# A decoder layer on eight cores: loads and norm steps in another order, FFN weights in half-megabyte pieces, the residual by a diagonal on TensorE

### What is the reference?

```python
def reference(x, g_pre_mix, w_in, w_pool, pool_scale, rel_bias, sinks, w_out,
              g_post_mix, g_pre_ffn, w_gate, w_up, w_down, g_post_ffn):
    # x (1, 1024, 1024); w_in (1024, 1280); w_gate, w_up (1024, 2816); w_down (2816, 1024)
    h = rmsnorm(x, g_pre_mix)
    proj = h @ w_in                                # 512 pool | 512 q | 128 k | 128 v
    pool_out = multiscale_pool(u, w_pool, pool_scale)      # trailing windows 2, 4, 8, 16
    attn_out = sliding_window_attention(q, k, v, rel_bias, sinks)   # window 128, 8 heads on 2
    mix = concatenate([pool_out, attn_out]) @ w_out
    x = x + rmsnorm(mix, g_post_mix)
    h = rmsnorm(x, g_pre_ffn)
    f = (silu(h @ w_gate) * (h @ w_up)) @ w_down
    return x + rmsnorm(f, g_post_ffn)
```

### What was edited?

Input and the key and value weights come in loads with rows of 4 KB in place of 2 KB; the halo is loaded between the two key and value pieces. Every FFN piece of 1 MB becomes two of 0.5 MB, with twice the number of casts and subtractions at half the size; the casts run 8 pieces of 0.5 MB ahead in place of 4 of 1 MB, and gate and up have four PSUM banks instead of two. The input of the FFN is no longer the transpose of `x1`: TensorE adds `x_own` times the identity and `scaled` times a diagonal matrix of the norm's factor in PSUM, and VectorE computes `x1` itself afterwards. At the end half of the second to last `down` piece is multiplied ahead of the last transposes. Table loads, `q_tok`, `u_tok` and two transposing steps trade places in their queues.

```diff
-PIECES = [("kv", i, 1, 512) for i in range(4)]
+PIECES = [("kv", i, 1, 1024) for i in range(2)]
...
-    PIECES += [("gate_up", 2 * _g + i, 2, 1024) for i in range(2)]
+    PIECES += [("gate_up", 4 * _g + i, 1, 1024) for i in range(4)]
     if _g >= LAG:
-        PIECES += [("down", _g - LAG, 2, 1024)]
-PIECES += [("down", GROUPS - 2, 2, 1024)]
+        PIECES += [("down", 2 * (_g - LAG) + c, 1, 1024) for c in range(FF_TILES)]
+PIECES += [("down", 2 * (GROUPS - 2) + c, 1, 1024) for c in range(FF_TILES)]
...
-HOLD_CLOCK = 9
-HOLD_BETWEEN = 1
-AHEAD = 4
+HOLD_CLOCK = 4
+AHEAD = 8
...
-BANK_GATE_UP = (7, 0)
+BANK_GATE_UP = (7, 0, 1, 2)
...
-            for h in range(2):
-                sp.dma_start(x_own[:, HALF * h:HALF * h + HALF], x2[OWN][:, HALF * h:HALF * h + HALF]).then_inc(x_in[h], 16)
+            sp.dma_start(x_own[:, :], x2[OWN]).then_inc(x_in, 16)
             load_piece(PIECE[("kv", 0)])
+            sp.dma_start(x_halo[:, :], x2[HALO]).then_inc(halo_in, 16)
             load_piece(PIECE[("kv", 1)])
-            sp.dma_start(x_halo[:, :], x2[HALO]).then_inc(halo_in, 16)
-            load_piece(PIECE[("kv", 2)])
-            load_piece(PIECE[("kv", 3)])
-            for i in range(4):
+            load_piece(PIECE[("q", 0)])
+            for i in range(1, 4):
                 load_piece(PIECE[("q", i)])
...
@@ -377,20 +375,20 @@
             by_channels(HALO)
             act.wait_ge(meant, 2)
             nc.scalar.activation(x_root, x_mean, ACT.Sqrt).then_inc(rooted, 1)
+            load_table(ACT.Exp)
             high(PIECE[("q", 0)])
             high(PIECE[("q", 1)])
-            load_table(ACT.Exp)
             high(PIECE[("q", 2)])
             high(PIECE[("q", 3)])
             high(PIECE[("u", 0)])
             high(PIECE[("u", 1)])
+            await_used(act, PIECE[("q", 3)])
+            act.wait_ge(rs_ready, 2)
+            nc.scalar.activation(q_tok[:, :], ps[:, BANK_Q, :], ACT.Copy, scale=rs_q).then_inc(q_ready, 1)
...
-            await_used(act, PIECE[("q", 3)])
-            act.wait_ge(rs_ready, 2)
-            nc.scalar.activation(q_tok[:, :], ps[:, BANK_Q, :], ACT.Copy, scale=rs_q).then_inc(q_ready, 1)
...
-            probs_by_keys(0)
             await_used(act, PIECE[("u", 3)])
             nc.scalar.activation(u_tok[:, OWN, :], ps[:, BANK_U[OWN], :], ACT.Copy, scale=rs_of[OWN]).then_inc(u_own_ready, 1)
+            probs_by_keys(0)
...
-            load_table(ACT.Sqrt)
-            high(FFN_PIECES[0])
-
...
+            high(FFN_PIECES[0])
+            load_table(ACT.Sqrt)
+            high(FFN_PIECES[1])
             await_used(act, PIECE[("out", 4)])
             square_mean(ps[:, BANK_OUT[0], :], mix_sum[:, 0:1], out_squared)
-            high(FFN_PIECES[1])
+            high(FFN_PIECES[2])
...
-            high(FFN_PIECES[2])
+            for at in range(3, 10):
+                high(FFN_PIECES[at])
             act.wait_ge(x1_ready, 4)
...
-            high(FFN_PIECES[3])
...
+            silu_of(0)
             for at, n in enumerate(FFN_PIECES):
                 what, i, _, _ = PIECES[n]
-                if what == "gate_up" and i % 2 == 1:
-                    silu_of(i // 2)
-                    if i > 1:
-                        hidden_hi(i // 2 - 1)
-                if at + AHEAD < len(FFN_PIECES):
+                if what == "gate_up" and i % 4 == 3 and i > 3:
+                    silu_of(i // 4)
+                    if i > 7:
+                        hidden_hi(i // 4 - 1)
+                if what == "gate_up" and i == 9:
+                    hidden_hi(0)
+                if 10 <= at + AHEAD < len(FFN_PIECES):
                     high(FFN_PIECES[at + AHEAD])
...
+            low(FFN_PIECES[1])
             dve.wait_ge(g_mix_ready, 1)
             dve.wait_ge(out_squared, 1)
             nc.vector.tensor_scalar(mix_part, mix_sum[:, 0:1], EPS, None, ALU.add).then_inc(mix_part_ready, 1)
             nc.vector.tensor_tensor(scaled[:, 0:HALF], ps[:, BANK_OUT[0], :], g_mix[:, 0:HALF], ALU.mult).then_inc(out_scaled, 1)
-            dve.wait_ge(out_squared, 2)
-            nc.vector.tensor_tensor(scaled[:, HALF:D], ps[:, BANK_OUT[1], :], g_mix[:, HALF:D], ALU.mult).then_inc(out_scaled, 1)
             dve.wait_ge(mix_rooted, 1)
             nc.vector.reciprocal(mix_rs, mix_root).then_inc(mix_rs_ready, 1)
             dve.wait_ge(mix_rs_ready, 1)
+
+            nc.vector.tensor_scalar(diag, ident, mix_rs, None, ALU.mult).then_inc(diag_ready, 1)
+            dve.wait_ge(out_squared, 2)
+            nc.vector.tensor_tensor(scaled[:, HALF:D], ps[:, BANK_OUT[1], :], g_mix[:, HALF:D], ALU.mult).then_inc(out_scaled, 1)
...
-            for i in range(4):
-                residual(i)
-            for i in range(4):
-                ffn_input_lo(i)
-            low(FFN_PIECES[1])
+            ffn_input_lo(0)
+            ffn_input_lo(1)
             low(FFN_PIECES[2])
+            ffn_input_lo(2)
+            ffn_input_lo(3)
+            low(FFN_PIECES[3])
+            low(FFN_PIECES[4])
+            residual(0)
+            residual(1)
+            low(FFN_PIECES[5])
+            residual(2)
+            residual(3)
+            for at in range(6, 10):
+                low(FFN_PIECES[at])
             dve.wait_ge(x1_rooted, 1)
...
-            low(FFN_PIECES[3])
...
+            hidden(0)
             for at, n in enumerate(FFN_PIECES):
                 what, i, _, _ = PIECES[n]
-                if what == "gate_up" and i % 2 == 1:
-                    hidden(i // 2)
-                    if i > 1:
-                        hidden_lo(i // 2 - 1)
-                if at + AHEAD < len(FFN_PIECES):
+                if what == "gate_up" and i % 4 == 3 and i > 3:
+                    hidden(i // 4)
+                    if i > 7:
+                        hidden_lo(i // 4 - 1)
+                if what == "gate_up" and i == 9:
+                    hidden_lo(0)
+                if 10 <= at + AHEAD < len(FFN_PIECES):
                     low(FFN_PIECES[at + AHEAD])
...
-                for k in (2 * i, 2 * i + 1):
+                for k in range(4 * i, 4 * i + 4):
                     await_xt(b, k)
                     last = nc.tensor.matmul(ps[:, BANK_KV[b], 0:4 * HEAD_DIM], x_t[:, b, k, :],
-                                            whole_weights(n, 256 * (k % 2), 256), start=k == 0, stop=k == KD - 1)
...
             for h in range(2):
-                pe.wait_ge(x_in[h], 16)
                 transpose_input(OWN, h, x_own)
             keys_and_values(OWN, 0)
-            keys_and_values(OWN, 1)
             pe.wait_ge(halo_in, 16)
             for h in range(2):
                 transpose_input(HALO, h, x_halo)
-            keys_and_values(OWN, 2)
             keys_and_values(HALO, 0)
+            keys_and_values(OWN, 1)
             keys_and_values(HALO, 1)
-            keys_and_values(HALO, 2)
...
+            pool_input(3)
             transpose_probs(0)
-            pool_input(3)
-            attend(0)
...
+            attend(0)
...
+
+            for t in range(KD):
+                nc.tensor.matmul(ps[:, BANK_X1[t // 2], P * (t % 2):P * (t % 2) + P], x_own[:, P * t:P * t + P], ident,
+                                 start=t % 2 == 0, stop=False)
             hold_clock(HOLD_CLOCK)
-            for i in range(4):
-                pe.wait_ge(x1_ready, i + 1)
+            pe.wait_ge(diag_ready, 1)
+            for t in range(KD):
+                pe.wait_ge(out_scaled, t // 4 + 1)
+                last = nc.tensor.matmul(ps[:, BANK_X1[t // 2], P * (t % 2):P * (t % 2) + P], scaled[:, P * t:P * t + P], diag,
+                                        start=False, stop=t % 2 == 1)
+                if t % 2 == 1:
+                    last.then_inc(x1t_full, 1)
+
+            def gate_up(g, i):
+                n = PIECE[("gate_up", 4 * g + i)]
+                if g >= 4 and i == 0:
+                    pe.wait_ge(hid_ready, g - 3)
+                await_lo(n)
                 for k in range(2):
...
+                    t = 2 * i + k
                     if g == 0:
                         pe.wait_ge(x1_lo, t + 1)
-                    last = product(ps[:, BANK_GATE_UP[g % 2], :], [x1g_t[:, p, t, :] for p in (HI, LO)],
+                    last = product(ps[:, BANK_GATE_UP[g % 4], :], [x1g_t[:, p, t, :] for p in (HI, LO)],
...
-            def down(g):
-                n = PIECE[("down", g)]
+            def down(g, c):
+                n = PIECE[("down", 2 * g + c)]
                 pe.wait_ge(hid_lo, g + 1)
                 await_lo(n)
-                for c in range(FF_TILES):
-                    for h in range(2):
-                        last = product(ps[:, BANK_DOWN[h], :], [hid_t[:, g % 2, p, P * c:P * c + P] for p in (HI, LO)],
-                                       weights(n, D * c + HALF * h, HALF), (g, c) == (0, 0), False)
+                for h in range(2):
+                    last = product(ps[:, BANK_DOWN[h], :], [hid_t[:, g % 2, p, P * c:P * c + P] for p in (HI, LO)],
```

(64 more changed lines are left out.)

### What does the profiler show before the change?

One profiled execution on the slowest core, in us unless ns is written; L12 is line 12 of the kernel. 1 busy time (PEld: TensorE's weight loads), 2 busy tenths in 40 slices (PEclk: granted clock), 3 DMA queues, 4 the chain that ended last, 5 costly groups with the idle time before them and its releaser, 6 DMA issues.

```text
span 163.6 us, 1945 instructions; the slowest of 8 cores (159.8 to 163.6 us)
## 1 busy us (share of the span) xinstructions
PE 149.1 (91%) x703; PEld 117.0 (72%) x703; DVE 127.0 (78%) x152; ACT 113.5 (69%) x145; POOL 7.7 (5%) x11
## 2 busy tenths in 40 slices
PE   6889997979999899999999999999999999895960
PEld 6677676459688667688888888888887777683740
DVE  0482885997896996999999997977759698779133
ACT  3535867759999699997778686568467765865340
POOL 1300013000000007000000000000000000000000
PEclk9999999999999999999999999999999999999598
DMA  4999999999999999999999999999999999810003
GB/s 141 219 309 266 358 327 314 344 323 354 335 314 328 296 331 356 338 312 346 352 306 336 346 338 328 342 348 348 304 350 334 350 340 337 292 61 0 0 0 130
DMA packets 9085, 46.90 MB, mean 287 GB/s; under 512 B 1010, under 2 KB 1138, under 8 KB 4980
## 3 DMA queue, kind: packets, MB, share of 16 engines
q1 hardware_dynamic: 8930, 46.70, 86.2%
q10 hardware_dynamic: 146, 0.09, 0.3%
HBM read 46.26 MB, written 0.52 MB: 286 GB/s over the span
## 4 chain that ended last, share of the span: by engine, by line
DMA 40%; DVE 25%; ACT 14%; PE 7%; issue 6%; SPq 5%; DVEq 0%; ACTq 0%
DVE split L505 18%; DMA raw<-w_down 15%; DMA raw<-w_gate_up 14%; DMA raw<-w_u 11%; ACT split L353 8%; SPq L289 4%; DVE logits L564 2%; ACT split L350 2%; PE ps L694 2%; PE ps L696 2%; PE ps L695 2%; ACT L357 2%; ACT xg L452 1%; DVE q_t L657 1%; PE ps L815 1%
## 5 line engine op out<-in xcount | busy, mean ns | idle before, releaser
L505 DVE TENSOR_TENSOR split<-raw,split 128x2048 fp32r<-128x2048 f32 (+1 forms) x46 | 89.6, 1965 | 18.7 <-ACT split L353 18.5
L353 ACT CAST split<-raw 128x2048 fp32r<-128x2048 f32 (+1 forms) x46 | 75.6, 1649 | 23.5 <-DMA raw<-w_gate_up 12.9
L694 PE MATMUL ps<-split,xg 128*128 128x512 f32 x104 | 42.0, 404 | 1.9 <-DVE split L505 1.9
L696 PE MATMUL ps<-split,xg 128*128 128x512 f32 x104 | 40.6, 391 | 0.0
L695 PE MATMUL ps<-split,xg 128*128 128x512 f32 x104 | 40.6, 391 | 0.0
L694 PEld LDWEIGHTS ps<-split,xg 128*128 128x128 f32 x104 | 19.5, 188 | 9.2 <-DVE split L505 4.2
L694 PE MATMUL ps<-split,mix_t 128*128 128x512 f32 x60 | 25.1, 418 | 0.1
L696 PE MATMUL ps<-split,mix_t 128*128 128x512 f32 x60 | 24.2, 403 | 0.0
L695 PE MATMUL ps<-split,mix_t 128*128 128x512 f32 x60 | 24.0, 400 | 0.0
L696 PEld LDWEIGHTS ps<-split,xg 128*128 128x128 f32 x104 | 19.5, 188 | 4.3
L695 PEld LDWEIGHTS ps<-split,xg 128*128 128x128 f32 x104 | 19.6, 188 | 3.6
(11 more groups left out here) (102 smaller groups left out, 120.7 us busy)
## 6 DMA issues: line engine op xcount, KB each, us to landing
raw<-w_gate_up SPq DMA_DIRECT2D x22, 1024.0 KB, 21.2
raw<-w_down SPq DMA_DIRECT2D x10, 1024.0 KB, 21.2
raw<-w_out SPq DMA_DIRECT2D x8, 512.0 KB, 17.8
raw<-w_q SPq DMA_DIRECT2D x4, 512.0 KB, 11.3
raw<-w_u SPq DMA_DIRECT2D x4, 512.0 KB, 15.5
raw<-w_kv SPq DMA_DIRECT2D x4, 256.0 KB, 6.9
raw<-w_last SPq DMA_DIRECT2D x2, 512.0 KB, 22.2
x_own<-x SPq DMA_DIRECT2D x2, 256.0 KB, 3.7
```

The costliest lines, as they stand in the source:

```text
L353: last = nc.scalar.copy(half(n, HI), whole(n))
L505: last = nc.vector.tensor_tensor(half(n, LO), whole(n), half(n, HI).bitcast(F32), ALU.subtract)
L694: nc.tensor.matmul(to, x[HI], w[HI], start=start, stop=False)
L696: return nc.tensor.matmul(to, x[LO], w[HI], start=False, stop=stop)
```

### What were the times without the change?

| | before |
|---|---|
| time, two runs | 165.38 and 176.02 us |
| time of the profiled execution | 165.34 us |
| its span, slowest core | 163.6 us (cores 159.8 to 163.6) |
| TensorE busy | 149.1 us (91%) |
| VectorE busy | 127.0 us (78%) |
| ScalarE busy | 113.5 us (69%) |
| moved by DMA | 46.90 MB, mean 287 GB/s |
| GB/s from 0 to 10, 10 to 20, 80 to 100, 140 to 150 us | 205, 310, 333, 121 |
| granted clock from 80 to 150 us, and from 150 us on | 1.00 and 0.82 |
| low part, piece of 1 MB and of 0.5 MB (L505) | 2.29 and 1.22 us |
| high part, piece of 1 MB and of 0.5 MB (L353) | 1.91 and 1.04 us |

### Faster or slower?

Run time went up by 6.7%.

The kernel after takes 176.91 us (median of 11 runs, 175.47 to 178.72) where the kernel before takes 165.53 us (10 runs); the ratio is 1.0668, 95% interval 1.0628 to 1.0707. The forecast was 160.5 us in 157 to 166.

The account below looks back on a forecast made before the run. DMA until about 145 us and TensorE in the FFN were taken to bound the kernel together. 165.4 less 1.5 (start), 1.3 (norm) and 3.2 (end), plus 1 (VectorE), gave 160.4 us, forecast as 160.5, range 157 to 166 us.

Parts of the forecast that it names:

- That the DMA stream would go on as it was: Weight loads: DMA runs at its full share from 10 us until all weights have landed at about 145 us.
- Norm, 1.3 us to be saved: Between mixer and FFN: the diagonal takes the residual off the path and smaller pieces end TensorE's wait, saving 1.3 us.
- The wait of 0.77 us for the second piece: After the first FFN input: TensorE waits 0.77 us during two whole 1 MB subtractions; smaller pieces end it.
- End, 3.2 us to be saved: Kernel end: half a `down` piece put there and earlier casts remove the 1.84 us wait and most slow clock, 3.2 us.
- the casts done earlier: Kernel end: the last hidden group stood behind a queue of casts; earlier casts were to help remove the 1.84 us wait.
- Start, 1.5 us to be saved: First 20 us: 4 KB rows lift DMA towards the later 333 GB/s, counted as 1.5 us saved.
- Smaller pieces, 1 us charged: FFN: six subtractions per group replace three, 0.45 us more per group on VectorE; 1 us charged where it falls behind.
- strongest way to the other side: FFN: VectorE becomes the limit, adding 5 us over 11 groups, about 167 us; slower by over 2% got 0.07.
- Its second half: FFN, within the 167 us case: last casts still wait for loads and TensorE drops its clock more often in these waits.

### Why was the prediction wrong?

The main cause of the 6.7%: small steps stand too late in queues that run in order, and the dearest of them stops the weight loads. The load queue waits for `x1` before it fetches the gain row of the last norm; the change made `x1` ready at 67 us instead of 57 us. DMA stood still from about 61 to 70 us (share 0.10 from 60 to 70 us, in the kernel before 1.02), and the last load landed at 158.9 us instead of 146.7 us on the slowest core. With that one row asked for later, the ratio fell from 1.0668 to 1.0300. With only this wait lengthened in the kernel before, the ratio rose to 1.0556. The rest was small steps behind casts and subtractions of later pieces: with the first and the last hidden groups moved ahead of them as well, the ratio fell to 0.9907.

- **That the DMA stream would go on as it was.** The forecast took the full DMA share until about 145 us for granted and looked for savings around it. The step that failed is a missing term: the diagonal takes `x1` off the transposing path, but not off the path of the load queue, which waits for it. The kernel before already waited 11.3 us there without harm, since the loads already asked for lasted that long; the wait is now 21.4 us. With the four residual steps merely put together it was 17.7 us, and the kernel took 173.06 us, ratio 1.0593.
- **Norm, 1.3 us to be saved.** Not saved. From the last product of the output projection to the first of the FFN it was 4.54 us (53.52 to 58.06 us) and is 4.50 us (54.85 to 59.35 us). The diagonal was ready at 56.63 us, but TensorE took it up at 57.55 us, after its products of the input with the identity and four filler matmuls that keep it busy; these 0.9 us are the same on all eight cores. That the fillers ate the saving is read from the order of the rows: no run leaves them out. The wait of 0.77 us for the second piece went, as forecast (TensorE busy 9.74 us from 60 to 70 us, before 9.00). But the new order put the first hidden groups behind splits for later pieces: with the row moved TensorE still waited 1.90 and 2.16 us at 78 to 83 us and then ran matmuls 0.43 us apart until 89 us. With the first hidden groups moved up too this gap was gone from the trace, and the ratio fell only from 1.0300 to 1.0209, because TensorE then met the wait at the end.
- **End, 3.2 us to be saved.** The step "the casts done earlier" failed. The forecast wanted the wait of 1.84 us for the last hidden groups and most of the slow clock behind it to go. Casts eight pieces ahead stand in front of the last activations, and each waits for its load; TensorE waited 3.59 us instead of 1.84 us and ran at the lower clock again (0.50 from 164 to 166 us). With the last activations put ahead of the last two splits the wait and the slow matmuls behind it went, and the ratio fell from 1.0209 to 0.9907 (161.83 us). With the row and these two groups of steps moved, all the rest of the change is in place, and the kernel is 0.9% faster than the one before, not the 3% of the forecast. The 3.59 us were spent right in front of the half `down` piece that was put ahead of the last transposes; what that piece is worth by itself no run shows.
- **Start, 1.5 us to be saved.** Mis-sized. In the first 10 us the cores moved 186 to 207 GB/s before and 188 to 225 after. By the medians of the cores, 196 and 207 GB/s, that is 0.11 MB more, some 0.3 us at 333 GB/s. With the row later and the first loads as in the kernel before the kernel took 167.52 us against 168.25 us, within the intervals. What the new loads seem to change is how far the cores lie apart, and the time is that of the slowest. The last product of the output projection started at 53.2 to 54.4 us before and starts at 51.9 to 55.4 us after: the median of the cores is 0.7 us earlier, the last core 1.0 us later. With only the row moved it is 51.9 to 55.3 us, with the first loads put back as well 53.1 to 54.7 us, each in one execution.
- **Smaller pieces, 1 us charged.** The forecast's 0.45 us more per group on VectorE comes to 5 us; the subtractions of the splits take 93.7 us instead of 89.6 us. Yet with all three places mended VectorE was busy 10.0 us of 10 from 80 to 130 us and TensorE too: no waiting for it is seen there. The forecast's strongest way to the other side, at 167 us, named VectorE as the limit; that was not it. Its second half, casts that wait for the last loads and a lower clock in these waits, was right, and was underpriced.

The Trainium skill, "TensorE: Matmul & The Clock Gate", section "Architectural detail: the array is 16× 32×32, not 1× 128×128", calls the queues of ScalarE and VectorE strict first in, first out. The trace agrees: in the kernel after ScalarE casts the two last pieces, waiting 0.20 us for each load, and only then takes group 9's high part at 160.39 us, although its transposes were done by 155.7 us.

### What carries over to other kernels?

Before a step is moved off the compute path, list everyone who waits for its result, the load queue above all, and read how long that wait may last before the loads in flight run out. Casting further ahead fills a queue with instructions that wait for loads; whatever small step the matmuls need next has to stand in front of them. When a mended gap hardly moves the time, look for the next wait that the faster engine now reaches.

### What did the runs show of the hardware?

- While nothing was loaded, no engine slowed down: in the kernel after TensorE was busy 9.74 of 10 us. The bill came later: with only the wait lengthened in the kernel before, TensorE was busy 8.98 us of 10 from 60 to 70 us, as in that kernel (9.00), and fell short only from 80 to 100 us (9.09 and 9.11 of 10, before 10.00).
- A wait of TensorE cost more than its own length, and not in proportion to it. With the row moved it had two transposes and nothing else from 78.1 to 82.8 us; then the granted clock stood at 0.50, which is 1.2 GHz of 2.4, and matmuls of 512 columns started 0.43 us apart instead of 0.23 us. This held until about 88.8 us, with some 14 such starts, so the clock cost 14 times 0.20, some 2.8 us, on top of the waits of 1.90 and 2.16 us. At the end of the kernel before, a wait of 1.84 us was followed by some 8 such starts, 1.6 us. In the kernel after the waits of 1.88 and 4.29 us near 80 us were followed by only some 8 as well, since part of the slow stretch passed within the wait (granted clock 0.74 from 80 to 82 us and 0.50 from 82 to 84 us, with no matmul in either).
- Rows of 4 KB seem to hold up a small load of the other queue. The 80 KB of constants, asked for on ScalarE's queue, had landed 3.1 to 4.3 us after their issue on all cores of the three kernels with first loads in 2 KB rows, and 4.3 to 7.3 us after it in the kernel after. In four more kernels with 4 KB rows it was 3.9 to 6.3 us, so the ranges touch. In the kernel after the four cores that waited longest for them (6.4 to 7.3 us) came last to the end of the output projection, at 53.6 to 55.4 us, the others at 51.9 to 52.4 us. It is not the only cause: in the kernel with all three places mended a core whose constants came after 4.1 us got there last, at 56.0 us. The Trainium skill, "DMA: Bandwidth & Descriptors", section "Queues, rings and completion order", says that each DMA engine takes turns between queues, a packet at a time. The later landings would fit that, but no run separates row size from the number and order of loads.
